# Down projections: another order of turns in the second half, residual pieces moved, and a subtraction given to GpSimd

### Which function is being tuned?

```python
def conv_ffn(h, w_up, dw, w_down):
    u = causal_depthwise_conv(h @ w_up, dw)
    gate, val = jnp.split(u, 2, axis=-1)
    return (jax.nn.silu(gate) * val) @ w_down      # (256, 5632) @ (5632, 2048)

def reference(x, ...):
    for i in range(DEPTH):                         # DEPTH = 2
        ...
        x = layer_norm(ALPHA * x + y, norm_g[i, 0], norm_b[i, 0])
        y = conv_ffn(x, ffn_w_up[i], ffn_dw[i], ffn_w_down[i])
        x = layer_norm(ALPHA * x + y, norm_g[i, 1], norm_b[i, 1])
    return x
```

### Which lines change?

The second half of a down projection takes its turns in the order 0, 1, 3 to 9, 2, 10, with the loads to match. The second half's `correct` stands between the splits of the last two turns. Residual pieces 2 and 3 are made between the splits of the first half's last turn. The low parts of the forms are made by GpSimd, and `forms_dve` leaves them out.

```diff
+ORDER = [list(range(KF // RING)), [0, 1] + list(range(FORMS_FROM, FORMS_TO)) + [2, FORMS_TO]]
...
+        def forms_low(pool, l, h, r):
+
+            i, g = (2 * l + h) * N_FORMS + r - FORMS_FROM, 2 * r + 1
+            pool.wait_ge(forms_rounded, i + 1)
+            nc.gpsimd.tensor_tensor(forms_lo[:, r % 2], forms[:, 8 * g:8 * g + 7, :], forms_hi[:, r % 2].bitcast(F32),
+                                    ALU.subtract).then_inc(forms_split, 1)
+
+        def pool_down(pool, l):
+
+            name = f"down{l}"
             pool.wait_ge(chunks_done, TURN[name] * RING)
-            load_rows(pool, n, slice(0, HALF))
+            load_rows(pool, 2 * l, slice(0, HALF))
+            forms_low(pool, l, 0, FORMS_FROM)
+            forms_low(pool, l, 0, FORMS_FROM + 1)
             pool.wait_ge(chunks_done, (TURN[name] + FORMS_FROM + 1) * RING)
-            load_rows(pool, n, slice(HALF, D))
+            load_rows(pool, 2 * l, slice(HALF, D))
+            for r in range(FORMS_FROM + 2, FORMS_TO):
+                forms_low(pool, l, 0, r)
...
@@ forms_dve
-            v.wait_ge(forms_rounded, i + 1)
-            g = 2 * r + 1
-            nc.vector.tensor_tensor(forms_lo[:, r % 2], forms[:, 8 * g:8 * g + 7, :], forms_hi[:, r % 2].bitcast(F32),
-                                    ALU.subtract).then_inc(forms_split, 1)
...
@@ down_phase
                 elif update is None:
                     keep_first(eng, i - 1)
-                    split_turns(eng, first + 1, FORMS_FROM - 1)
+                    splits(eng, first + 1)
...
                     splits(eng, first + 1, [2, 3])
-                    update(2)
-                    splits(eng, first + 2, [0])
-                    update(3)
-                    splits(eng, first + 2, [1, 2, 3])
                 for r in range(FORMS_FROM, FORMS_TO):
-                    (forms_act if update is None else forms_dve)(eng, l, first + r, r, i * N_FORMS + r - FORMS_FROM)
-                split_turns(eng, first + FORMS_TO, n - FORMS_TO)
-                if h == 1:
+                    (forms_act if update is None else forms_dve)(eng, l, first + ORDER[h].index(r), r,
+                                                                 i * N_FORMS + r - FORMS_FROM)
+                turn = first + ORDER[h].index(FORMS_TO - 1) + 1
+                if h == 0 and update is not None:
+                    for c in (2, 3):
+                        splits(eng, turn, [c - 2])
+                        update(c)
+                    splits(eng, turn, [2, 3])
+                elif h == 0:
+                    splits(eng, turn)
+                else:
+                    splits(eng, turn)
                     if update is None:
                         keep_first(eng, i)
                     else:
                         correct(eng, l, 1)
+                    splits(eng, turn + 1)
                 after_half(h, first + n)
...
@@ gpsimd, layer 1
-            load_down_rows(pool, 2, "down1")
+            pool_down(pool, 1)
+            forms_low(pool, 1, 1, FORMS_FROM)
...
-                    pool.wait_ge(chunks_done, (TURN["down1"] + KF // RING + FORMS_FROM + 3 * i + c) * RING)
+                    pool.wait_ge(chunks_done, (TURN["down1"] + KF // RING + 1 + 4 * i + c) * RING)
                     pool.dma_start(rows[:, i, cols], broadcast_rows(v[1, 1:2, cols])).then_inc(rows_landed[3], 16)
+                    if 4 * i + c + FORMS_FROM + 1 < FORMS_TO:
+                        forms_low(pool, 1, 1, 4 * i + c + FORMS_FROM + 1)
```

More of the change, by code:

```diff
@@ L318, in form_pair @@
         def form_pair(pe, l, h, r):
-            n, buffer = 2 * l * N_FORMS + r - FORMS_FROM, r % 2
+            n, buffer = (2 * l + h) * N_FORMS + r - FORMS_FROM, r % 2
             first, last = r == FORMS_FROM, r == FORMS_TO - 1
-            chunks = h * KF + (TURN[f"down{l}"] + r) * RING
-            pe.wait_ge(forms_split, h * N_FORMS + (n + 1))
+            chunks = h * KF + (TURN[f"down{l}"] + ORDER[h].index(r)) * RING
+            pe.wait_ge(forms_split, n + 1)
             if first:
                 pe.wait_ge(ffn[l].free, 4 + KF)
-                pe.wait_ge(corrected, h * CORRECTIONS + (2 * l * CORRECTIONS + 1))
+                pe.wait_ge(corrected, (2 * l + h) * CORRECTIONS + 1)
             pe.wait_ge(lo_ready, chunks + 3)
@@ L334, in form_pair @@
                          ).then_inc(chunks_done, 1)
-            pe.wait_ge(sums_split, h * N_FORMS + (n + 1))
+            pe.wait_ge(sums_split, n + 1)
             form_product(2, buffer, sums_hi[:, 0], sums_lo[:, 0], 7, first, last)
@@ L340, in down @@
         def down(pe, l, free, done):
[L342 to L352, removed]
+            name = f"down{l}"
+            for h in range(2):
+                src_ready = (ffn[l].lo, FFN_STEP) if h == 0 else None
+                for t, r in enumerate(ORDER[h][:-1]):
+                    for slot in range(RING):
+                        if FORMS_FROM <= r < FORMS_TO and slot >= 2:
+                            if slot == 2:
+                                form_pair(pe, l, h, r)
+                            continue
+                        k = r * RING + slot
+                        source_wait(pe, src_ready, k)
+                        rows_chunk(pe, h * (KF // RING) + (TURN[name] + t), slot, hT, four_parts(k), k == 0,
+                                   False, lambda b: pe.wait_ge(free, h * (b + 1) + 1))
                 end = range(KF - RING, KF)
@@ L434, in half_loads, with down_loads, turn_loads @@
                          [v[:, k, bass.ds(h * HALF + n * BANK, BANK)] for n in range(2)])
[L436 to L444, removed]
+        def down_loads(sp, l):
+            n, first = KF // RING, TURN[f"down{l}"]
+            def turn_loads(h, turn, r):
+                for s in range(RING):
+                    rowsv = w_down[l][bass.ds(r * (RING * P) + s * P, P), h * HALF:(h + 1) * HALF]
+                    load(sp, turn, s, [rowsv[:, i * BANK:(i + 1) * BANK] for i in range(2)])
+            with sp.Fori(0, n) as r:
+                turn_loads(0, r + first, r)
+            with sp.Fori(0, 2) as r:
+                turn_loads(1, r + (first + n), r)
+            with sp.Fori(FORMS_FROM, FORMS_TO) as r:
+                turn_loads(1, r + (first + n - 1), r)
+            for r in ORDER[1][-2:]:
+                turn_loads(1, first + n + ORDER[1].index(r), r)
         def load_rows(eng, n, columns):
@@ L450, in load_rows @@
                               ).then_inc(rows_landed[n], 16)
-        def load_down_rows(pool, n, name):
+        def forms_low(pool, l, h, r):
[4 more added lines that the diff above has]
+        def pool_down(pool, l):
+            name = f"down{l}"
             pool.wait_ge(chunks_done, TURN[name] * RING)
-            load_rows(pool, n, slice(0, HALF))
+            load_rows(pool, 2 * l, slice(0, HALF))
+            forms_low(pool, l, 0, FORMS_FROM)
+            forms_low(pool, l, 0, FORMS_FROM + 1)
             pool.wait_ge(chunks_done, (TURN[name] + FORMS_FROM + 1) * RING)
-            load_rows(pool, n, slice(HALF, D))
+            load_rows(pool, 2 * l, slice(HALF, D))
+            for r in range(FORMS_FROM + 2, FORMS_TO):
+                forms_low(pool, l, 0, r)
         class Norm:
@@ L1080, in _ @@
             group_loads(sp, "up0", KF // 2)
-            half_loads_k(sp, "down0", KF)
+            down_loads(sp, 0)
             in_loads(sp)
@@ L1084, in _ @@
             group_loads(sp, "up1", KF // 2)
-            half_loads_k(sp, "down1", KF)
+            down_loads(sp, 1)
             for tok, c in ((0, 0), (0, 1), (1, 0), (1, 1), (0, 2), (1, 2), (1, 3), (0, 3)):
@@ L1128, in _ @@
             first_low(0, "up0")
-            load_down_rows(pool, 0, "down0")
+            pool_down(pool, 0)
+            for r in range(FORMS_FROM, FORMS_TO):
+                forms_low(pool, 0, 1, r)
             first_low(1, "w_in")
@@ L1539, in after @@
                         if n % 2 == 1:
-                            v.wait_ge(res, 16 * n - 8)
+                            v.wait_ge(res, 16 * n)
                         add(h, 0)
```

### Where does the old version spend its time?

The page is one execution under the profiler, slowest core; times in us unless marked ns, Lnnn a source line. Parts: engine busy times, 40 slices in busy tenths (PEclk is TensorE's granted clock), DMA queues, the critical chain, the costliest instruction groups (busy, mean ns, idle before and its releaser), DMA issues.

```text
span 2043.8 us, 35865 instructions
## 1 busy us (share of the span) xinstructions
PE 2016.3 (99%) x11356; PEld 1732.5 (85%) x11356; DVE 1588.9 (78%) x2487; ACT 1052.3 (51%) x1373; POOL 221.3 (11%) x144
## 2 busy tenths in 40 slices
PE   9999999999999999999999999999999999999997
PEld 8877888888888888788799988888888888887885
DVE  5477677777777678979899998677677777778898
ACT  4455464444444445546666565544444444446464
POOL 1000000000000000000199950000000000000001
PEclk9999999999999999999999999999999999999999
DMA  7534646656665666556466656565665665666674
GB/s 263 191 128 131 194 152 198 193 180 189 200 186 180 199 194 226 185 192 201 144 185 187 176 178 199 168 186 179 203 186 177 199 193 180 190 215 207 196 231 154
DMA packets 347266, 383.87 MB, mean 188 GB/s; under 512 B 23311, under 2 KB 269631, under 8 KB 346897
## 3 DMA queue, kind: packets, MB, share of 16 engines
q1 hardware_dynamic: 344320, 373.12, 58.2%
q0 software_dynamic: 2288, 7.34, 1.2%
q10 hardware_dynamic: 576, 2.36, 0.3%
HBM read 380.24 MB, written 2.10 MB: 187 GB/s over the span
## 4 chain that ended last, share of the span: by engine, by line
PE 76%; DVE 13%; DMA 5%; issue 2%; ACT 1%; SPq 1%; POOL 1%; POOLq 0%; DVEq 0%; ACTq 0%
PE ps L404 32%; PE ps L400 16%; PE ps L1925 8%; DMA raw<-in_ffn_w_down_dram 5%; PE ps L260 5%; PE ps L262 5%; PE ps L261 5%; DVE w_lo L228 4%; DVE forms_lo L897 1%; SPq L216 1%; DVE sums L894 1%; DVE sums L889 1%; DVE sums L892 1%; PE ps L275 1%; DVE raw L890 1%
## 5 line engine op out<-in xcount | busy, mean ns | idle before, releaser
L223 ACT ACTIVATE w_hi<-raw 128x1024 fp32r<-128x1024 f32 x704 | 741.2, 1058 | 609.0 <-PE ps L404 265.5
L228 DVE TENSOR_TENSOR w_lo<-raw,w_hi 128x1024 fp32r<-128x1024 f32 x636 | 768.9, 1222 | 301.2 <-ACT w_hi L223 296.5
L404 PE MATMUL ps<-xT,w_hi 128*128 128x512 f32 x2800 | 960.7, 394 | 0.0
L400 PE MATMUL ps<-xT,w_lo 128*128 128x256 f32 x2800 | 749.7, 277 | 0.0
L404 PEld LDWEIGHTS ps<-xT,w_hi 128*128 128x128 f32 x2800 | 513.2, 188 | 107.3
L400 PEld LDWEIGHTS ps<-xT,w_lo 128*128 128x128 f32 x2800 | 525.9, 188 | 14.9
L260 PE MATMUL ps<-w_hi,hT 128*128 128x512 f32 x604 | 237.4, 393 | 0.0
L261 PE MATMUL ps<-w_lo,hT 128*128 128x512 f32 x604 | 235.5, 390 | 0.0
L262 PE MATMUL ps<-w_hi,hT 128*128 128x512 f32 x604 | 235.3, 390 | 0.0
L1925 PE MATMUL ps<-xT,w_hi 128*128 128x256 f32 x1024 | 186.8, 284 | 1.7 <-DVE xT L807 1.4
L1925 PEld LDWEIGHTS ps<-xT,w_hi 128*128 128x128 f32 x1024 | 160.2, 192 | 2.9 <-DVE xT L807 2.0
(11 more groups left out here) (228 smaller groups left out, 2015.0 us busy)
## 6 DMA issues: line engine op xcount, KB each, us to landing
raw<-in_ffn_w_up_dram SPq DMA_DIRECT2D x704, 256.0 KB, 3.1
raw<-in_ffn_w_down_dram SPq DMA_DIRECT2D x352, 256.0 KB, 3.6
raw<-in_conv_w_in_dram SPq DMA_DIRECT2D x128, 256.0 KB, 3.1
raw<-in_attn_wq_dram SPq DMA_DIRECT2D x64, 256.0 KB, 3.3
raw<-in_attn_wo_dram SPq DMA_DIRECT2D x64, 256.0 KB, 3.3
raw<-in_conv_w_out_dram SPq DMA_DIRECT2D x64, 256.0 KB, 3.4
raw<-in_attn_wk_dram SPq DMA_DIRECT2D x16, 256.0 KB, 5.2
raw<-in_attn_wv_dram SPq DMA_DIRECT2D x16, 256.0 KB, 3.8
```

The costliest lines, as they stand in the source:

```text
L223: nc.scalar.activation(w_hi[:, slot, :], raw[:, slot, :], ACT.Copy).then_inc(hi_ready, 1)
L228: v.tensor_tensor(w_lo[:, slot, :], raw[:, slot, :], w_hi[:, slot, :].bitcast(F32), ALU.subtract).then_inc(lo_ready, 1)
L400: nc.tensor.matmul(ps[:, bank, 0:T], wl, xT[:, k, 0:T], start=False, stop=False, skip_group_check=True)
L404: mm = nc.tensor.matmul(ps[:, bank, :], wh, xT[:, k, :], start=(k == 0), stop=(k == KD - 1), skip_group_check=True)
```

### How long did it take before?

| What | Busy or mean |
|---|---|
| TensorE (PE) | 2016.3 us, 99% of the span |
| VectorE (DVE) | 1588.9 us, 78% |
| ScalarE (ACT) | 1052.3 us, 51% |
| GpSimd (POOL) | 221.3 us, 11% |
| L228, low part of a weight slot on VectorE, 128 x 1024, in 915 to 979 us | 1219 ns |
| L897, low part of the forms on VectorE, 128 x 896, in 915 to 979 us | 1085 ns |
| L901, low part of the weight sums on VectorE, 128 x 1536, in 915 to 979 us | 1750 ns |
| L1137, the same kind of subtraction on GpSimd, 128 x 1024, x62 in the convolution's input product | 2413 ns |
| 796 to 862 us (form turns, first half, layer 0): PE, DVE busy | 64.73 of 66, 59.18 |
| 915 to 979 us (form turns, second half, layer 0): PE, DVE busy | 63.89 of 64, 59.35 |
| 1829 to 1895 us (first half, layer 1): PE, DVE busy | 64.88 of 66, 59.30 |
| 1947 to 2011 us (second half, layer 1): PE, DVE busy | 64.00 of 64, 59.58 |

### What did the forecast say?

TensorE, almost never idle, was taken to bound both down projections, so VectorE time counts only where TensorE waits or at the norms. Terms -4 - 2.6 + 2.4, about -4.2 us, gave 2039.5 us, range 2035.5 to 2043.

### Faster or slower?

The edit cost 0.75% of the run time.

The changed kernel takes 2058.82 us (median of 4 runs, 2057.57 to 2062.19), the kernel before 2043.41 us (4 runs, 2042.45 to 2044.09). The ratio is 1.0075, with a 95% interval of 1.0063 to 1.0087: it is slower, by 0.75%. The profiled execution took 2059.57 us, with a span of 2057.8 us.

A forecast was written before the change was run, and what follows sets the result against it.

The forecast's parts named there:

- VectorE has regained part of that, and I charge +1.2 us a layer: First half's last turn: two residual pieces of 2.41 us each between the splits were charged +1.2 us a layer.
- The second half's own turns were at TensorE's pace, and gain nothing: Second halves of the down projections: their turns already ran at TensorE's pace, so no gain was taken.
- I take 2 us off the end, and as much off the norm of layer 0: Ends of both second halves: corrections a turn earlier let the norm's adds start sooner, about -4 us in all.
- I take -1.3 us a layer: First halves: giving GpSimd the low halves takes 1.08 us off VectorE's form turn, shortening weight-load waits; -1.3 us a layer.
- The strongest way to a slower time: Form turns: GpSimd holds up VectorE's subtractions by 1 us in each of 28, some 2062 us; slower had chance 0.08.

### Why was the prediction wrong?

It foresaw 2039.5 us, faster; measured were 2058.82 us, slower by 0.75%.

**The main cause.** Two residual pieces (VectorE's preparation of the residual for the norm, 2.41 us each) now stand between the splits of the first half's last turn, ahead of the low halves of slots 1 and 2. TensorE takes the first bank's products of slots 0, 1 and 2 one behind the other and waits 1.62 and 2.67 us for these two low halves; during the second wait its granted clock falls to 0.50, and about twelve matmuls behind it run at that. The last turn (from the start of its third matmul to that of its last) grows from 10.63 to 17.36 us in layer 0 and from 10.78 to 16.62 us in layer 1. With the pieces put behind the four splits and all else kept, the kernel took 2046.22 us, 12.6 less; with the pieces moved alone in the kernel before, 2055.69 us, 11.1 more than that kernel.

**The step that failed: "VectorE has regained part of that, and I charge +1.2 us a layer".** This charged the pieces' place for making TensorE wait in the last turn. The term was named, and in the right place, but it is 6.7 and 5.8 us. Two things in it were wrong. VectorE regained nothing: from one form turn to the next it takes 10.68 or 10.69 us in layer 0 after the change, in all but two of 12, and 10.35 to 10.78 before in all but two, and over the first half six of these steps sum to 65.71 us after and 65.72 before. GpSimd's subtraction made two of VectorE's low halves 1.94 us longer (4.29 for 2.35 us) where it freed 1.08 us. Nor had VectorE a lead without that: with the subtraction given back to it the waits were 1.58 and 2.67 us. So of the pieces' 4.82 us TensorE waited 4.29. And the wait carries a second price, the slow clock, about 2.4 us, that the sum didn't have. Even with a faster VectorE the charge would have been too small: with GpSimd's subtraction cut to a few columns, and the rest left out, the last turn still took 14.19 us, 3.6 more than before the change.

**"The second half's own turns were at TensorE's pace, and gain nothing".** The sum put them at nothing. They lose 2.40 and 3.37 us. With only the new order and the earlier corrections left of the change they lose 3.1 and 5.2 us, so GpSimd isn't needed for it; with GpSimd's subtraction cut to a few columns they lose 0.6 us in layer 0 and gain 0.4 in layer 1. The turn with the first half's corrections is now followed at once by form turns, and TensorE's weight loads wait from the first of them on (2.18 us there in layer 0). The second half's own corrections come only behind the form turns, so in layer 0 these waits go with the new order: with the pieces moved alone and the old order kept, the second halves took 115.63 and 115.64 us, and no weight load is listed as waiting in them. What the turn between did for them is not shown. It was not only time for VectorE, which stood idle for 5.34 us ahead of the first of these waits, until a transfer of weights from memory landed. In layer 1 much of the 5.2 us is one idle time of 2.50 us in a later form turn, with the clock at 0.50 behind it, and its cause stays open.

**"I take 2 us off the end, and as much off the norm of layer 0".** This was for adding the corrections a turn earlier. It was right in mechanism, and somewhat small: the end gained 2.15 us and the norm of layer 0 gained 3.28. In layer 0 the earlier correction also cut TensorE's wait ahead of the transposes from 2.7 to 0.6 us, behind which the clock had fallen to 0.50 before the change.

**"I take -1.3 us a layer" in the first halves for the operation given to GpSimd.** Not found: with the subtraction given to GpSimd and nothing else changed, the first halves take 119.54 and 118.29 us against 118.51 and 118.23, and the kernel 2047.02 us, 0.18% slower. The 4.0 us of waits that this was drawn from cover both halves of layer 0: 2.9 us of them lie in the first half and 1.1 us in the second, whose turns were thus not wholly at TensorE's pace. After the change the first half's weight loads of form products wait 3.9 us.

**The strongest way to a slower time**, that GpSimd's operation holds up VectorE's beside it, was real as a mechanism, but not the cause: with the subtraction given back to VectorE the changed kernel took 2057.53 us, hardly less than 2058.82. That its 2062 us came near the measured time is chance.

### What carries over to other kernels?

Work that doesn't feed the bottleneck engine belongs behind the operations that feed it, into a time in which its own engine waits: with the same two pieces of each layer behind all four splits and not between them the kernel was 12.6 us faster, and its first halves were within 0.7 us of what they had been before the change. An operation given to another engine frees only what that engine doesn't hold up: look for durations beside it that grow (2.35 to 4.29 us). When a saving at the end of a stage is bought with another order inside it, time the stage apart from its end, for here the norms gained 5.4 us (3.28 + 2.15) and the second halves gave 5.8 us (2.40 + 3.37) back.

### What did the runs show of the hardware?

TensorE's granted clock fell to 0.50 behind short waits: behind 1.62 and 2.67 us with three matmuls between them, with GpSimd's subtraction cut short behind a single idle time of 2.16 us that followed dense work, and with only the new order and the earlier corrections left behind one of 2.50 us in the second half of layer 1. It didn't fall in the second half of layer 0 of that last kernel, where TensorE was idle for 1.78 us. The Trainium skill, page "TensorE: Matmul & The Clock Gate", section "What's actually happening", describes a clock gated by activity; the two levels seen here, 0.50 and 1.00, agree with it.

A subtraction on GpSimd (2.12 us at its shortest, 6.08 at its longest) and VectorE's operations with two inputs in SBUF stretch each other: single low halves of 1.22 us took up to 3.16 us.
